# Attention bias tables exponentiated in the projection stage, and output gates computed through tanh

## The chip, the cores and the metric

One Trainium2 chip, eight cores, one program on all of them. Each core has a matrix engine (TensorE, PE; PEld is its weight load), a vector engine (VectorE, DVE), an activation engine (ScalarE, ACT), a general engine (GpSimd, POOL) and a synchronisation engine (SyncE, SP). Each engine runs its own instruction stream in the order in which the program emitted it; engines meet at semaphores. DMAs are issued by SP (its queue is written SPq in the rows) and by POOL (POOLq). The metric is the device time of the slowest of the eight cores, in microseconds.

## The reference

The layer works on 2 sequences of 8192 tokens with 1024 features; each core takes 2048 tokens.

```python
h = rms_norm(x, norm_mix)
q_a, k_a, v_a, q_b, k_b, v_b, g_a, g_b = split(h @ w_in)      # 8 heads of 64; B has 2 key heads
o_a = neighbourhood_attention(rms(q_a), rms(k_a), v_a, rpb)   # softmax(q k / 8 + bias), 8 x 16 window
o_b = sliding_window_attention(rms(q_b), rms(k_b), v_b, sink, t5_table)   # +-128 tokens, T5 bias
y = sigmoid(g_a) * (o_a @ w_branch_a) + sigmoid(g_b) * (o_b @ w_branch_b)
x = x + y @ w_out
h = rms_norm(x, norm_ffn)
x = x + (silu(h @ w_gate) * (h @ w_up)) @ w_down
```

## The kernel before

**Stage one** (projection) handles 20 tiles of 128 tokens in the order 0, 1, 18, 19, 2, 3, ... 17. The first four are halo tiles, which only supply keys and values to neighbours and have two or three groups of matmuls (`kA`, `vA`, and `kvB` for two of them); the other sixteen are the core's own and have nine (also `qA`, `qB` and the gates `g0` to `g3`). The input weights `Win` come in nine DMAs issued by POOL in the order kA, vA, kvB, qA, qB, g0 to g3, of 1024 KB each as stored in bfloat16 (kvB 512 KB). In the loop over positions i, the program emits: loading x of i + 3 (`A_load`, SP); squares and 1/rms of i + 2 (`A_stat`, ACT then two POOL operations); transposes of i + 1 (`A_tx`, PE, then ACT copies them to `hT`); the groups of i (`A_groups`: PE, each evicted by ACT, with DVE reductions of squares for the head norms); then `emit_rstd` of i (two POOL operations, the second a power of 26 columns, L424); then `A_ttr` of i - 1 (PE transposes of the normalised q and k, evicted by DVE and ACT). Within the groups of i stands a hook: DVE normalises q and k of i - 1 (`A_normalize`, which needs `emit_rstd` of i - 1) and scales x of i + 2 (`A_scale`, L396). At i = 1 `late_setup` issues nine small loads of constants on SP and makes DVE wait for the last of them, `sinkexp` (L304). The gates go through `Sigmoid` (L490) into a bfloat16 tensor `gts` in device memory. There are five rotating PSUM banks for the groups.

**Stage two a** (attention) has 128 slots (5 of kind A and 3 of kind B for each of 16 tiles; tiles 2 to 13 first, then the edge tiles 0, 1, 14, 15). A slot is eight score matmuls (L681), an `Exp` on ACT into `PR` (L686), a DVE multiplication by the exponentiated bias table (L696), and eight value matmuls (L714). The tables, 20 pieces of 128x1024, are loaded at the stage's beginning by POOL with a cast from float32 (`tabAsb`, `tabBsb`, over the space of `Win`), in three DMAs that wait for each other; `table_tok` exponentiates each piece in place on ACT before its first use (L624): eight pieces in the first tile's slots, twelve in those of the four edge tiles.

**Stage two b** loads gates back (`gsh`), multiplies them with the two branch products on DVE (L859, L860), adds, transposes, multiplies by `Wout`, adds x (L894), normalises and transposes for the last stage. **Stage three** is the SwiGLU.

Of the kernel before, what the change touches and what calls it, by code (L numbers as in the profile page):

```python
# [6 lines left out]
BF16 = mybir.dt.bfloat16  # L7
AF = mybir.ActivationFunctionType
# [131 lines left out]
def build_program():  # L140
# [45 lines left out]
    w_down = din("w_down", [FF, D])  # L186
    out = nc.dram_tensor("out", [TOK, D], F32, kind="ExternalOutput").ap()
    gts = nc.dram_tensor("gts", [NT, 128, 2048], BF16).ap()

    def at(name, shape, dt, rel):  # L190
        nbytes = int(np.prod(shape[1:])) * (4 if dt == F32 else 2)
# [39 lines left out]
    ssq = [at("ssq%d" % i, [128, 32], F32, o + 128 * i) for i in range(2)]; o += 256  # L231
    rstd = [at("rstd%d" % i, [128, 32], F32, o + 128 * i) for i in range(2)]; o += 256
    identf = at("identf", [128, 128], F32, o); o += 512
    assert o <= CB

    tabAsb = at("tabAsb", [128, 15, 1024], BF16, QKV_END)
# [190 lines left out]
    def A_groups(e, mid_hook=None):  # L427
# [14 lines left out]
        for gi, gname in enumerate(glist):  # L442
            a, bb = col_groups[gname]
            w = bb - a
            n = st["n"]; st["n"] += 1
            bk = n % NGB
            pb = bank(PS_G + bk)
            W("pe", bank_free[bk])
            W("pe", tok_a6[e])
            W("pe", tokW[gname])  # L450
            for c in range(8):
                ins = PE.matmul(pb[:, 0:w], lhsT=hT[b][:, c * 128:(c + 1) * 128], rhs=Win[:, c, a:bb],  # L452
                                start=(c == 0), stop=(c == 7))
            tg_ = ev_g.inc(ins)
            tg_last = tg_
            if gname in ("qA", "kA", "qB", "kvB"):
                m = st["m"]; st["m"] += 1
                s = m % 2
                nh, wn = (2, 128) if gname == "kvB" else (8, 512)
                c0 = NORM_C0[gname]  # L460
                q0 = NORM_OFF[gname]
                W("act", tg_)
                W("act", raw_free[par])
                ACT.activation(out=raw[par][:, q0:q0 + wn], in_=pb[:, 0:wn], func=AF.Copy)  # L464
                if gname == "kvB":
                    W("act", tok_vones)
                    ACT.activation(out=VB[:, e - 1, :, 0:64],
                                   in_=pb[:, 128:256].rearrange("p (h d) -> p h d", d=64), func=AF.Copy)
                W("act", sq_free[s])
                tsq = ev_sq.inc(ACT.activation(out=sq[s][:, 0:wn], in_=pb[:, 0:wn], func=AF.Square))  # L470
                bank_free[bk] = tsq
                W("dve", tsq)
                tred = ev_red.inc(DVE.tensor_reduce(out=ssq[par][:, c0:c0 + nh],  # L473
                                                    in_=sq[s][:, 0:wn].rearrange("p (h d) -> p h d", d=64),
                                                    axis=AX.X, op=ALU.add))
                sq_free[s] = tred
                tred_last = tred
            elif gname == "vA":
                W("act", tg_)
                W("act", tok_vones)  # L480
                tv = ev_sq.inc(ACT.activation(out=VA[:, e, :, 0:64],
                                              in_=pb[:, 0:512].rearrange("p (h d) -> p h d", d=64), func=AF.Copy))
                bank_free[bk] = tv
            else:
                k = int(gname[1])
                gm = st["gm"]; st["gm"] += 1
                s = gm % 2
                W("act", tg_)
                W("act", gsb_free[s])
                tsg = ev_sq.inc(ACT.activation(out=gsb[s][:], in_=pb[:, 0:512], func=AF.Sigmoid))  # L490
                bank_free[bk] = tsg
                W("sp", tsg)
                gsb_free[s] = EV('gst%d' % s).inc(SP.dma_start(out=gts[tt, :, k * 512:(k + 1) * 512], in_=gsb[s][:]), dma=True)
            if gi == hook_at and mid_hook is not None:
                mid_hook()
            if last and gi == 3:
                emit_rstd(e, tred_last)
            if last and gi == 6:
                A_normalize(e)
# [72 lines left out]
    A_scale(ORDER[1])  # L572
    A_tx(ORDER[0])

    def mid_hook(i):
        if i >= 1:
            A_normalize(ORDER[i - 1])
# [2 lines left out]
    for i in range(NE + 1):  # L580
        if i == 1:
            late_setup()
        if i + 3 < NE:
            A_load(ORDER[i + 3])
        if i + 2 < NE:
# [2 lines left out]
            A_tx(ORDER[i + 1])  # L588
        if i < NE:
            A_groups(ORDER[i], (lambda j=i: mid_hook(j)))  # L590
        if i >= 1:
            A_ttr(ORDER[i - 1])

    p1_done = [st["psT2_free"], gsb_free[0], gsb_free[1], tok_lastgrp[ORDER[NE - 1]], tok_lastgrp[ORDER[NE - 2]]]

    W("pool", [tok_lastgrp[ORDER[NE - 1]], tok_lastgrp[ORDER[NE - 2]]])
    tok_tabA = EV("tabA").inc(POOL.dma_start(out=tabAsb[:, 0:5, :].rearrange("p a b -> p (a b)"),
                                             in_=tabA[:, 0:5 * 1024]), dma=True)
    W("pool", tok_tabA)
    tok_tabB = EV("tabB").inc(POOL.dma_start(out=tabBsb[:].rearrange("p a b -> p (a b)"), in_=tabB), dma=True)  # L600
    W("pool", tok_tabB)
    tok_tabE = EV("tabE").inc(POOL.dma_start(out=tabAsb[:, 5:15, :].rearrange("p a b -> p (a b)"),
                                             in_=tabA[:, 5 * 1024:15 * 1024]), dma=True)
    ev_wb = EV("wb")
    W("pool", tok_tabE)
    W("pool", p1_done)
# [3 lines left out]
    W("act", late["sinkld"])  # L610
    tok_sinkexp = EV("sinkexp").inc(ACT.activation(out=sinkexp[:], in_=sinkexp[:], func=AF.Exp))
    ev_te = EV("tabexp")
    tab_ready = {}

    def table_tok(kind, idx):
        key = (kind, idx)
        if key not in tab_ready:
            if kind == "A":
                W("act", tok_tabA if idx < 5 else tok_tabE)
                v = tabAsb[:, idx, :]  # L620
            else:
                W("act", tok_tabB)
                v = tabBsb[:, idx, :]
            tab_ready[key] = ev_te.inc(ACT.activation(out=v, in_=v, func=AF.Exp))  # L624
        return tab_ready[key]
    tabE = {"tok": None, "tokB": None}

    def exp_B_table():
        W("act", tok_tabB)
        tabE["tokB"] = ev_te.inc(ACT.activation(out=tabBsb[:], in_=tabBsb[:], func=AF.Exp))  # L630

    def exp_edge_tables():
        W("act", tok_tabE)
        for k in range(1, 3):
            v = tabAsb[:, 5 * k:5 * (k + 1), :]
            tabE["tok"] = ev_te.inc(ACT.activation(out=v, in_=v, func=AF.Exp))

    ev_S = EV("S")
    ev_add = EV("add")
    ev_exp = EV("exp")  # L640
# [22 lines left out]
    def emit_S(n):  # L663
# [16 lines left out]
            cb = _cbA(h) if kind == "A" else h  # L680
            ins = PE.matmul(pS[:, cb * 128:(cb + 1) * 128], lhsT=lhsT, rhs=rhs, start=True, stop=True)  # L681
        tS = ev_S.inc(ins)
        ttab = table_tok(kind, tabA_index(t_, j) if kind == "A" else tabB_index(t_, j))
        W("act", tS)
        W("act", PR_free[n % 3])
        tE = ev_exp.inc(ACT.activation(out=PR[n % 3][:], in_=pS, func=AF.Exp))  # L686
# [152 lines left out]
    def B_ymm(t_):  # L839
# [3 lines left out]
        for c in range(2):  # L843
# [12 lines left out]
            W("dve", ty)  # L856
            W("dve", tok_gl[(t_, c)])
            W("dve", usb_free[c])
            t1 = ev_cmb.inc(DVE.tensor_tensor(out=usb[c][:], in0=pa, in1=gsh[c][:, 0, :], op=ALU.mult))  # L859
            t2 = ev_cmb.inc(DVE.tensor_tensor(out=pbk, in0=pbk, in1=gsh[c][:, 1, :], op=ALU.mult))  # L860
            gsh_free[c] = t2
            W("dve", t2)
            W("dve", ytok_free[b])
# [17 lines left out]
    def B_x2mm(t_):  # L881
# [9 lines left out]
        yT_free[b] = tx_  # L891
        W("dve", tx_)
        W("dve", tok_xl[t_])
        tr_ = ev_res.inc(DVE.tensor_tensor(out=xt2[b][:], in0=pX, in1=xt2[b][:], op=ALU.add))  # L894
        psX_free[0] = tr_
        W("sp", tr_)
        tok_x2st[t_] = EV('st2_%d' % b).inc(SP.dma_start(out=out[t_ * 128:(t_ + 1) * 128, :], in_=xt2[b][:]), dma=True)
# [205 lines left out]
```

How the kernel before makes its waits and increments, by code:

```python
    def inc(self, ins, dma=False):  # L133
        k = 16 if dma else 1
        ins.then_inc(self.sem, k)
        self.n += k
        return (self, self.n)
# [8 lines left out]
    def W(e, tok):  # L146
        if tok is None:
            return
        if isinstance(tok, list):
            for x in tok:
                W(e, x)
            return
        ev, val = tok
        key = (e, id(ev))
        if waited.get(key, 0) >= val:
            return
        waited[key] = val
        eng[e].wait_ge(ev.sem, val)
```

## Time and profile before

| what | us |
|---|---|
| median of 2 runs | 1137.76 (1137.19 to 1138.33) |
| the profiled execution's own time | 1142.48 |
| its span on the slowest core (core 7) | 1141.4 |
| spans of the eight cores | 1126.9 to 1141.4 |
| busy on core 7: PE, ACT, DVE, POOL | 1023.9, 438.0, 409.1, 150.9 |
| stage one, two a, two b, three, roughly, on core 7 | 0 to 331, 331 to 510, 510 to 680, 680 to 1141 |

The time of an execution is that of its slowest core. A row of the timeline or of the chain gives the start in microseconds from the span's start, the duration, the engine, the line, the operation and the operands; what stands in square brackets is how long the engine was idle before it, and what ended that. A row can stand for several instructions (x8). "Landing" is the time from a DMA's issue until its data are there.

### The profile page before, as it was taken

How to read it: one execution, taken by the hardware profiler on the slowest of the kernel's cores; microseconds unless marked ns; L12 is line 12 of the kernel's file. 1: busy time of each engine (PE TensorE's matmuls, PEld its weight loads, DVE VectorE, ACT ScalarE, POOL GpSimd, SP SyncE). 2: the span in 40 equal slices, each digit the busy share in tenths (PEclk: the TensorE clock that was granted, in tenths of full speed). 3: DMA queues.
4: the chain of work that ended last, by engine and by line, in shares of the span. 5: the costliest groups of instructions: out<-in, count | busy, mean ns of one | idle time of the engine just before them, and what ended most of it. 6: DMA issues, size and time to landing. Idle time of an engine off the chain costs nothing.

```text
span 1141.4 us, 17786 instructions; the slowest of 8 cores (1126.9 to 1141.4 us)
## 1 busy us (share of the span) xinstructions
PE 1023.9 (90%) x6674; PEld 527.0 (46%) x6674; DVE 409.1 (36%) x639; ACT 438.0 (38%) x660; POOL 150.9 (13%) x151
## 2 busy tenths in 40 slices
PE   1479999999957898878887889999999999999998
PEld 0235555455535666654443444444444444444443
DVE  1123344433335677655664652111221112112111
ACT  2345655566548788973433432110111011101110
POOL 4443322333220000000111101000000000000000
PEclk9789999999975556559998999999999999999999
DMA  8992221221146800005997935933000300030002
GB/s 162 173 157 70 70 71 51 71 73 52 34 100 123 149 2 2 2 23 150 243 207 192 244 135 106 178 77 111 19 1 20 111 19 0 20 111 19 1 19 92
DMA packets 49219, 98.67 MB, mean 86 GB/s; under 512 B 4208, under 2 KB 29808, under 8 KB 48752
## 3 DMA queue, kind: packets, MB, share of 16 engines
q0 software_dynamic: 18048, 35.65, 20.1%
q1 hardware_dynamic: 31088, 61.88, 16.2%
q8 instruction: 55, 0.90, 0.3%
q14 instruction: 28, 0.23, 0.1%
HBM read 108.01 MB, written 25.17 MB: 117 GB/s over the span
## 4 chain that ended last, share of the span: by engine, by line
PE 72%; DMA 12%; ACT 5%; issue 5%; DVE 5%; another core or an unknown queue 0%; POOL 0%; DVEq 0%; SPq 0%; ACTq 0%; POOLq 0%
PE ps L452 22%; PE ps L1037 13%; PE ps L974 12%; PE ps L969 12%; ACT PR L686 4%; DMA Win<-w_in 3%; PE ps L888 3%; PE ps L714 2%; DMA gsh<-gts 2%; DMA Wu<-w_up 2%; DMA out<-xt 2%; PE ps L681 2%; DVE PT L696 2%; PE ps L848 1%; PE ps L851 1%
## 5 line engine op out<-in xcount | busy, mean ns | idle before, releaser
L452 PE MATMUL ps<-Win,hT 128*128 128x512 bf16 (+1 forms) x1232 | 261.1, 373 | 23.0 <-DMA Win<-w_in 23.0
L452 PEld LDWEIGHTS ps<-Win,hT 128*128 128x128 bf16 x1232 | 120.9, 99 | 157.9 <-issue 33.4
L979 ACT ACTIVATE sgb<-ps 128x512 f32<-128x512 f32 x88 | 52.5, 597 | 362.1 <-PE ps L974 362.1
L974 PE MATMUL ps<-h2T,Wu 128*128 128x512 bf16 x704 | 166.3, 379 | 1.3 <-DMA Wu<-w_up 1.3
L969 PE MATMUL ps<-h2T,Wg 128*128 128x512 bf16 x704 | 166.3, 379 | 0.0
L1037 PE MATMUL ps<-Wd,uT 128*128 128x512 bf16 x704 | 152.6, 379 | 0.0
L983 DVE TENSOR_TENSOR uT<-ps,sgb 128x512 bf16<-128x512 f32 x88 | 60.9, 692 | 242.2 <-ACT sgb L979 242.2
L686 ACT ACTIVATE PR<-ps 128x1024 bf16<-128x1024 f32 x128 | 129.3, 1023 | 21.8 <-PE ps L681 18.2
L473 DVE TENSOR_REDUCE ssq<-sq 128x8 f32<-128x512 f32 (+1 forms) x70 | 40.8, 583 | 191.7 <-ACT sq L470 191.7
L974 PEld LDWEIGHTS ps<-h2T,Wu 128*128 128x128 bf16 x704 | 68.8, 98 | 84.7 <-issue 1.8
L1037 PEld LDWEIGHTS ps<-Wd,uT 128*128 128x128 bf16 x704 | 69.0, 98 | 83.0
L969 PEld LDWEIGHTS ps<-h2T,Wg 128*128 128x128 bf16 x704 | 68.8, 98 | 82.6
L424 POOL TENSOR_TENSOR rstd<-rstd,mhalf 128x26 f32<-128x26 f32 x20 | 92.5, 4624 | 3.0
L696 DVE TENSOR_TENSOR PT<-PR,tabAsb 128x1024 bf16<-128x1024 bf16 x80 | 54.7, 690 | 36.9 <-ACT PR L686 31.9
L1044 DVE TENSOR_TENSOR x2t<-ps,x2t 128x1024 f32<-128x1024 f32 x16 | 19.6, 1225 | 131.8 <-PE ps L1037 131.8
L888 PE MATMUL ps<-Wout,yTb 128*128 128x512 bf16 x256 | 57.9, 379 | 3.2 <-ACT yTb L878 3.2
L714 PE MATMUL ps<-VA,PT 128*128 128x65 bf16 x640 | 48.1, 239 | 12.7 <-DVE PT L696 11.4
L681 PE MATMUL ps<-QAT,KAT 64*128 64x128 bf16 x640 | 48.0, 300 | 12.0 <-ACT PR L686 9.4
L490 ACT ACTIVATE gsb<-ps 128x512 bf16<-128x512 f32 x64 | 38.2, 597 | 53.2 <-PE ps L452 51.8
L464 ACT ACTIVATE raw<-ps 128x512 f32<-128x512 f32 (+1 forms) x70 | 36.2, 518 | 48.4 <-PE ps L452 48.4
L714 PEld LDWEIGHTS ps<-VA,PT 128*128 128x128 bf16 x640 | 36.3, 125 | 29.5 <-issue 29.3
L848 PE MATMUL ps<-Wba,oTb 128*128 128x512 bf16 x128 | 35.7, 404 | 9.8 <-ACT oTb L836 9.8
(83 smaller groups left out, 836.7 us busy)
## 6 DMA issues: line engine op xcount, KB each, us to landing
xt<-xe SPq DMA_DIRECT2D x36, 512.0 KB, 5.7
Win<-w_in POOLq DMA_DIRECT2D x8, 1024.0 KB, 48.0
gts<-gsb SPq DMA_DIRECT2D x64, 128.0 KB, 1.7
gsh<-gts SPq DMA_DIRECT2D x32, 256.0 KB, 6.4
out<-xt SPq DMA_DIRECT2D x16, 512.0 KB, 5.7
x2t<-out SPq DMA_DIRECT2D x16, 512.0 KB, 3.5
out<-x2t SPq DMA_DIRECT2D x16, 512.0 KB, 2.6
Wg<-w_gate POOLq DMA_DIRECT2D x8, 704.0 KB, 9.6
```

What stands on the lines that cost most here:

```text
L424: tok_rstd[e] = ev_p.inc(POOL.tensor_tensor(out=rstd[par][:, 0:26], in0=rstd[par][:, 0:26], in1=mhalf[:, 0:26], op=ALU.pow))
L452: ins = PE.matmul(pb[:, 0:w], lhsT=hT[b][:, c * 128:(c + 1) * 128], rhs=Win[:, c, a:bb], start=(c == 0), stop=(c == 7))
L681: ins = PE.matmul(pS[:, cb * 128:(cb + 1) * 128], lhsT=lhsT, rhs=rhs, start=True, stop=True)
L686: tE = ev_exp.inc(ACT.activation(out=PR[n % 3][:], in_=pS, func=AF.Exp))
L696: tA = ev_add.inc(DVE.tensor_tensor(out=PT[n % 3][:], in0=PR[n % 3][:], in1=tb, op=ALU.mult))
L714: ins = PE.matmul(o_ap, lhsT=PT[n % 3][:, cb * 128:(cb + 1) * 128], rhs=rhs, start=(j == 0 and h % 4 == 0), stop=(j == nslot - 1 and h % 4 ...
L888: ins = PE.matmul(pX[:, c * 512:(c + 1) * 512], lhsT=yTb[b][:, k * 128:(k + 1) * 128], rhs=Wout[:, k, c * 512:(c + 1) * 512], start=(k == ...
L969: PE.matmul(pG, lhsT=Wg[:, c, j * 128:(j + 1) * 128], rhs=h2T[:, c, u * 512:(u + 1) * 512], start=(c == 0), stop=(c == 7))
L974: ins = PE.matmul(pU, lhsT=Wuj[:, c, jj * 128:(jj + 1) * 128], rhs=h2T[:, c, u * 512:(u + 1) * 512], start=(c == 0), stop=(c == 7))
L979: tsl = ev_silu.inc(ACT.activation(out=sgb[s_][:], in_=pG, func=AF.Silu))
L983: tu = ev_u.inc(DVE.tensor_tensor(out=uT[:, j, :], in0=pU, in1=sgb[s_][:], op=ALU.mult))
L1037: ins = PE.matmul(pD[:, c * 512:(c + 1) * 512], lhsT=uT[:, j, i * 128:(i + 1) * 128], rhs=Wd[:, j, c * 512:(c + 1) * 512], start=(j == 0), ...
```

## The change

Four things change. (1) In stage one, for every position i of the loop, POOL loads one raw table piece into a staging tile `tstg` (with a cast to bfloat16), ACT exponentiates it in place, and SP stores it to a new tensor `tabx` in device memory. There is one staging tile, so that the load of piece i waits on POOL for the store of piece i - 1. The load is emitted at the head of iteration i, the exponential and the store after the groups of i. (2) At the beginning of stage two a the three table DMAs read `tabx` (bfloat16) instead of the raw tables, after a wait for the store of piece 19; the exponentials in stage two a are gone, and DVE waits for the table DMAs itself. (3) The gates are stored as tanh(g/2). (4) On DVE, L859 and L860 become (gate + 1) times the product, and L894 halves the result as it adds x: `scalar_tensor_tensor` in place of `tensor_tensor`.

```diff
+    tabx = nc.dram_tensor("tabx", [128, 20 * 1024], BF16).ap()
+    tstg = at("tstg", [128, 1024], BF16, o); o += 2048
...
-                tsg = ev_sq.inc(ACT.activation(out=gsb[s][:], in_=pb[:, 0:512], func=AF.Sigmoid))
+                tsg = ev_sq.inc(ACT.activation(out=gsb[s][:], in_=pb[:, 0:512], func=AF.Tanh, scale=0.5))
...
+    def table_load(g):
+        src = tabA[:, g * 1024:(g + 1) * 1024] if g < 15 else tabB[:, (g - 15) * 1024:(g - 14) * 1024]
+        W("pool", stg["free"])
+        stg["ld"] = EV('tld').inc(POOL.dma_start(out=tstg[:], in_=src), dma=True)
+
+    def table_exp_store(g):
+        W("act", stg["ld"])
+        t_ex = ev_tex.inc(ACT.activation(out=tstg[:], in_=tstg[:], func=AF.Exp))
+        W("sp", t_ex)
+        stg["free"] = EV('tst').inc(SP.dma_start(out=tabx[:, g * 1024:(g + 1) * 1024], in_=tstg[:]), dma=True)
+        tok_tabst[g] = stg["free"]
...
     for i in range(NE + 1):
         if i == 1:
             late_setup()
+        if i < NE:
+            table_load(i)
         if i + 3 < NE:
             A_load(ORDER[i + 3])
...
             A_groups(ORDER[i], (lambda j=i: mid_hook(j)))
+            table_exp_store(i)
         if i >= 1:
             A_ttr(ORDER[i - 1])
...
+    W("pool", tok_tabst[19])
     tok_tabA = EV("tabA").inc(POOL.dma_start(out=tabAsb[:, 0:5, :].rearrange("p a b -> p (a b)"),
-                                             in_=tabA[:, 0:5 * 1024]), dma=True)
+                                             in_=tabx[:, 0:5 * 1024]), dma=True)
...
-        ttab = table_tok(kind, tabA_index(t_, j) if kind == "A" else tabB_index(t_, j))
+        if kind == "A":
+            ttab = tok_tabA if tabA_index(t_, j) < 5 else tok_tabE
+        else:
+            ttab = tok_tabB
...
-            t1 = ev_cmb.inc(DVE.tensor_tensor(out=usb[c][:], in0=pa, in1=gsh[c][:, 0, :], op=ALU.mult))
+            t1 = ev_cmb.inc(DVE.scalar_tensor_tensor(out=usb[c][:], in0=gsh[c][:, 0, :], scalar=1.0, in1=pa,
+                                                     op0=ALU.add, op1=ALU.mult))
...
-        tr_ = ev_res.inc(DVE.tensor_tensor(out=xt2[b][:], in0=pX, in1=xt2[b][:], op=ALU.add))
+        tr_ = ev_res.inc(DVE.scalar_tensor_tensor(out=xt2[b][:], in0=pX, scalar=0.5, in1=xt2[b][:],
+                                                  op0=ALU.mult, op1=ALU.add))
```

## Rows read from the trace of the kernel before

**Rows 1.** Chain that ended last, in order of time: start us, us, what.

```profile
38.78 3.47 PE ps L452 x8
...
89.34 14.69 PE ps L452 x72
105.20 14.69 PE ps L452 x72
...
326.17 11.15 DMA tabAsb<-tabA
```

**Rows 2.** Timeline of all engines from 0 to 95 us: start us, us, what.

```profile
13.68 0.78 SPq L300 DMA_DIRECT2D gtmp<-qna  x1
13.93 5.33 POOL L320 DMA_DIRECT2D Win<-w_in  x6
...
19.45 0.57 SPq L302 DMA_DIRECT2D sinkexp<-sink  x1
...
34.19 0.16 DVE L304 SCALAR_TENSOR_TENSOR qsA<-gtmp 128x1 f32<-128x1 f32 x1 [6.64 <-DMA sinkexp<-sink]
...
42.40 0.60 ACT L481 ACTIVATE VA<-ps 128x512 bf16<-128x512 f32 x1 [16.83 <-PE ps L452]
...
42.90 1.05 ACT L380 ACTIVATE junk<-xt 128x1024 bf16<-128x1024 f32 x1
...
48.95 5.31 POOL L424 TENSOR_TENSOR rstd<-rstd,mhalf 128x26 f32<-128x26 f32 x1
...
85.91 2.76 PE L452 MATMUL ps<-Win,hT 128*128 128x512 bf16 x16 [1.86 <-DMA Win<-w_in]
...
88.51 0.39 PE L543 MATMUL ps<-ident,qn 128*128 128x128 bf16 x4
```

**Rows 3.** DMA issues by line: count, KB each, median us to landing.

```profile
gts<-gsb SPq DMA_DIRECT2D x64, 128.0 KB, 1.7
...
out<-xt SPq DMA_DIRECT2D x16, 512.0 KB, 5.7
x2t<-out SPq DMA_DIRECT2D x16, 512.0 KB, 3.5
...
tabAsb<-tabA POOLq DMA_DIRECT2D x1, 2560.0 KB, 19.0
...
tabAsb<-tabA POOLq DMA_DIRECT2D x1, 1280.0 KB, 11.2
```

**Rows 4.** Groups by line and form: busy us, mean ns, idle before.

```profile
L424 POOL TENSOR_TENSOR rstd<-rstd,mhalf 128x26 f32<-128x26 f32 x20 | 92.5, 4624 | 3.0
...
L396 DVE SCALAR_TENSOR_TENSOR hb<-xt,rsx,gvec 128x1024 bf16<-128x1024 f32 x20 | 25.6, 1279 | 9.7 <-POOL rsx L387 9.7
...
L859 DVE TENSOR_TENSOR usb<-ps,gsh 128x512 f32<-128x512 f32 x32 | 21.9, 685 | 22.0 <-DMA gsh<-gts 12.7 <-PE ps L851 9.3
...
L894 DVE TENSOR_TENSOR xt<-ps,xt 128x1024 f32<-128x1024 f32 x16 | 19.6, 1222 | 6.4 <-PE ps L888 6.4
...
L624 ACT ACTIVATE tabAsb<-tabAsb 128x1024 bf16<-128x1024 bf16 x15 | 15.8, 1053 | 5.1 <-DMA tabAsb<-tabA 5.1
...
L611 ACT ACT_TABLE_LOAD x1 | 1.3, 1283 | 0.0
```

**Rows 5.** Timeline from 322 to 372 us: the first and the twelfth slot's value matmuls.

```profile
340.38 0.60 PE L714 MATMUL ps<-VA,PT 128*128 128x65 bf16 x8 [0.25 <-DVE PT L696]
...
360.14 0.62 PE L714 MATMUL ps<-VA,PT 128*128 128x65 bf16 x8
```

**Rows 6.** Stretches of the attention stage, line L686 alone: start:end, length, busy (count), clock.

```profile
402.10:433.90 31.80, 26.62 (x26) 0.50 0.01 2
460.20:507.40 47.20, 34.84 (x35) 0.50 0.01 2
```

**Rows 7.** Stretches: length, busy (count) of PE, PEld, DVE, ACT, POOL, then clock.

```profile
89.30:310.90 221.60, 221.60 (x1296) 114.62 (x1294) 86.70 (x151) 131.27 (x264) 75.58 (x54) 1.00 0.20 63
...
620.90:668.10 47.20, 42.61 (x282) 22.09 (x280) 31.39 (x41) 20.10 (x25) 5.89 (x13) 1.00 0.87 230
```

More of the change, by code:

```diff
@@ L573, in build_program @@
     A_tx(ORDER[0])
+    stg = {"free": None}
+    ev_tex = EV("tex")
+    tok_tabst = {}
+    def table_load(g):
[8 more added lines that the diff above has]
+        tok_tabst[g] = stg["free"]
     def mid_hook(i):
@@ L596, in build_program @@
     W("pool", [tok_lastgrp[ORDER[NE - 1]], tok_lastgrp[ORDER[NE - 2]]])
+    W("pool", tok_tabst[19])
     tok_tabA = EV("tabA").inc(POOL.dma_start(out=tabAsb[:, 0:5, :].rearrange("p a b -> p (a b)"),
-                                             in_=tabA[:, 0:5 * 1024]), dma=True)
+                                             in_=tabx[:, 0:5 * 1024]), dma=True)
     W("pool", tok_tabA)
-    tok_tabB = EV("tabB").inc(POOL.dma_start(out=tabBsb[:].rearrange("p a b -> p (a b)"), in_=tabB), dma=True)
+    tok_tabB = EV("tabB").inc(POOL.dma_start(out=tabBsb[:].rearrange("p a b -> p (a b)"),
+                                             in_=tabx[:, 15 * 1024:20 * 1024]), dma=True)
     W("pool", tok_tabB)
     tok_tabE = EV("tabE").inc(POOL.dma_start(out=tabAsb[:, 5:15, :].rearrange("p a b -> p (a b)"),
-                                             in_=tabA[:, 5 * 1024:15 * 1024]), dma=True)
+                                             in_=tabx[:, 5 * 1024:15 * 1024]), dma=True)
     ev_wb = EV("wb")
@@ L612, in build_program @@
     ev_te = EV("tabexp")
[L613 to L636, printed above, removed]
     ev_S = EV("S")
@@ L858, in B_ymm @@
             W("dve", usb_free[c])
-            t1 = ev_cmb.inc(DVE.tensor_tensor(out=usb[c][:], in0=pa, in1=gsh[c][:, 0, :], op=ALU.mult))
-            t2 = ev_cmb.inc(DVE.tensor_tensor(out=pbk, in0=pbk, in1=gsh[c][:, 1, :], op=ALU.mult))
+            t1 = ev_cmb.inc(DVE.scalar_tensor_tensor(out=usb[c][:], in0=gsh[c][:, 0, :], scalar=1.0, in1=pa,
+                                                     op0=ALU.add, op1=ALU.mult))
+            t2 = ev_cmb.inc(DVE.scalar_tensor_tensor(out=pbk, in0=gsh[c][:, 1, :], scalar=1.0, in1=pbk,
+                                                     op0=ALU.add, op1=ALU.mult))
             gsh_free[c] = t2
```

## The prediction

> **What bounds the kernel now.** I read the chain that ended last in order of time first. It stands on PE's projection matmuls from 89 us: each of the core's own tiles takes 14.69 us of matmuls and the next starts 15.86 us after the last one [rows 1]. Over that stretch PE is busy all of the time at full clock, ACT 131.3 of 221.6 us (14 tiles: 9.4 us of 15.86) and POOL 75.6 (5.4 us a tile) [rows 7]. So an exponential of 1.05 us per tile on ACT has room there. Before 89 us the limit is another: the timeline shows PE waiting for pieces of Win, the last time until 85.91 us, and the first own tile's groups end at 88.5 us [rows 2]. The four halo tiles have done their work by then, hidden behind that load. In attention the chain waits for tabA, issued at 326.17 us and 11.15 us long [rows 1]; then two regimes follow. Where no table piece is exponentiated there are 26 slots in 31.8 us, 1.22 us each, with PE at half clock; in the edge tiles, with 12 pieces beside them on ACT, 35 slots take 47.2 us, 1.35 each, at the same clock [rows 6]. After that PE is the limit again: in four tiles of stage two b it is busy 42.6 of 47.2 us at full clock [rows 7].
>
> The profiled execution took 1142.5 us (span 1141.4); the median of the other runs is 1137.8. I work out differences on the profile and add them to the median.
>
> **The exponentials taken out of attention: a gain of 11 us.** Edge tiles: 35 slots at 1.22 us would be 42.8 us in place of 47.2, a gain of 4.4. First tile: before, the first slot's value matmuls start at 340.38 us and the twelfth's at 360.14 [rows 5], since each slot has an exponential of a table piece before it on ACT and the B tables come late. After, the first scores are already exponentiated when tabA lands; if it lands at the same 337.3 us, the first value matmuls start some 0.9 us later at 338.2, the twelfth 11 x 1.22 us after that, plus some 1.5 us of waiting for tabB: 353.1. That is 7 us earlier. The bounds of both together: nothing (if another wait takes its place), and all 20 exponentials, 20 x 0.95 = 19 us (their 1.05 [rows 4], overlapped by a tenth).
>
> **The start of attention: no change.** tabA's load now waits for the last store: the last gate's eviction (0.6), the exponential (1.05) and the store come between, some 4 us after 326.17. The store of 256 KB lies between 1.7 us (128 KB of gates) and 5.7 (512 KB of output) [rows 3]; I take 2.4. The load then has half the bytes to read. The two casting loads, 1280 KB in 11.2 us and 2560 in 19.0, make 3.4 us plus 6.1 per 1000 KB [rows 3]; with half the variable part it is 7.3 us. That is 330.1 + 7.3 = 337.4, where it was. Bounds: 3.5 us (512 KB without a cast) to 11.2, so -4 to +4. In a sentence by itself: the Trainium skill, "DMA: Bandwidth & Descriptors", section on the anatomy of a DMA, fits 2.0 us plus bytes by 436 GB/s, which makes 5.0 us of this load and the sum 2.3 us less; the two casting loads here are far above that fit (5.0 and 8.0).
>
> **The start of the kernel: a loss of 47 us.** This term decides. POOL issues the first table load right behind the six Win loads that start at 13.93 us [rows 2], on the same queue. As the last Win piece arrives at 85.9 us, although it was issued before 19.3, I let the table piece follow it: 256 KB at 6.1 us per 1000 KB, 87.5 us. ACT's wait for it stands right behind the last eviction of tile 0, which ends at 43.0 us; the square of the fourth tile, which before started at 42.90 us [rows 2], is now behind that wait, and so is every eviction of the remaining halo tiles. Nothing hides that: 44 us of ACT's stream stand still, and with them PE, after one more tile's groups.
> Then the halo tiles run one by one, with further waits in line:
> - exp(0) ends at 88.6. SP, which waited for it, issues the store (0.4) and only then the nine small loads of `late_setup`, which took it from 13.68 to 20.02 us [rows 2]: now until 95.2. DVE waits for the last one. Before, that one landed at 34.2 us, 14.7 after its issue, under the full load of Win [rows 2]; now the queues are nearly empty. Bounds 1.7 (a small store) to 14.7; I take 4, nearer to the store: 98.8.
> - DVE then does the reductions of tile 1, normalises tile 0 and scales the fourth tile (1.28 us [rows 4]): 102.
> - PE transposes and runs the three groups of tile 18: 14.69 us are eight groups of 512 columns and one of 256, 1.73 a group, so 4.3, plus 1.7 because the first group after an idle time takes 3.47 us [rows 1]: 108.7; eviction and reduction: 110. Meanwhile tables 1 and 2 have come (POOL issues the latter at 105.9, after the power of tile 1), each some 5 us (3.4 + 1.6) after its issue.
> - POOL's two operations for tile 18, half a microsecond and 5.3 us for the power [rows 2], end at 115.8. Behind it on POOL stand the issue of the fourth table load (0.6) and the statistics of the second own tile (0.8). DVE scales that tile at 117.2 to 118.5, PE transposes it, and since PE does these transposes ahead of the groups of the first own tile, these start at 119.2. They need 14.69 + 1.7: 135.6 in place of 88.5.
> That is 47 us. Bounds: 40 (sink load in 1.7 us, power 4.6, groups warm) and 58 (sink load at 14.7).
>
> **The own tiles: nothing.** ACT has 10.5 of 15.86 us to do. POOL waits for the store of the tile before in parallel with its power operation (store about 2.4 us after the exponential; the power takes 4.6 on average, up to 5.3 [rows 2, 4], after the last reduction), so the wait costs no time of its own; the load then lands some 12 us after a tile's end and its exponential is due 17 us after it. If this cover is gone, see the third rival. Moved on SP: the store stands ahead of the next x load, which has a whole tile of slack.
>
> **Gates: nothing.** Same size, same bytes. L859 and L860 take 0.69 us and L894 1.22; the nearest scalar_tensor_tensor, L396 with 1024 columns, takes 1.28 against 1.22 [rows 4], so some 0.05 us more for each of five per tile, 0.25 x 16 = 4 us of DVE at most. DVE is busy 31.4 of 47.2 us where PE is busy 42.6 [rows 7], so I take 0; bounds 0 and 4. ACT's table loads are weighed at one place: the trace shows one of 1.28 us ahead of the attention's first exponential [rows 4], so Sigmoid and Exp are not in one set. The Trainium skill, "ScalarE: Activation LUTs", section on table sets, puts tanh into the set of exp, by which that load goes and none is added; the trace of before has no Tanh and can't show it. That load lies in the wait for tabA, so by that rule the sum stays.
>
> **Sum:** 47 - 11 + 0 = +36 us, 1137.8 + 36 = 1174 us (1178.5 for a profiled execution).
>
> **Rivals.**
> (a) The table piece does not wait for Win: if the DMA engines serve both loads side by side, exp(0) comes within the 44 us in which the halo tiles wait anyway. The start then costs 0 to 10 us, and the gain of 11 stands: 1127 to 1137, not slower than before. It decides if the first piece lands before about 55 us. For it: 16 engines with a queue each. Against it: POOL has one queue, and the last Win piece arrives some 67 us after its issue [rows 2]. 0.09.
> (b) Tanh and Exp are in different sets. Then each position has two more table loads of 1.28 us: hidden in the own tiles (9.4 + 1.05 + 2.6 = 13.1 of 15.86), exposed in the four halo positions, +10: 1184. 0.05. By the page's 2.66 us for a whole switch it would be 15.8 of 15.86 us, still just hidden.
> (c) The chain load, exponential, store, load does not fit into an own tile, because loads take twice as long beside the x loads and gate stores. Then each tile is 1 to 2 us longer: +16 to +32, 1190 to 1206. Against it: 5 us of slack. 0.07.
> (d) The halo tiles recover faster than I think (small loads land at once, POOL's power overlaps): a start loss of 25 to 38 and 1152 to 1165. Within 2% below 1160. 0.14.
> The forecast has 0.65.
>
> **Range and chances.** About 2% (23 us) is what a measurement of this kernel can tell from no change. The forecast's own range is +40 - 19 to +58 - 4, 1159 to 1192. To hold 8 in 10 I stretch it to 1152 for (d) and end at 1192. Faster by over 2% needs the start for nothing and all 19 us and more: 0.03. Within 2%: the rest of (a), half of (d) and some of the forecast's lower end, 0.16. Slower: 0.81.
>
> **What would show it.** Right: ACT idle from about 43 to 87 us, released by the staging tile's load; PE idle with it; DVE's L304 waiting until some 99 us; the second own tile's groups starting near 137 us and 15.86 us apart from then on; no exponential of tables in attention, the edge tiles at 1.22 us a slot at half clock; only two or three ACT table loads. Wrong: a first table piece that lands long before the last Win piece; own tiles more than 15.86 us apart; a clock of PE in attention that rises over the whole stage once ACT is relieved, by which up to 0.25 us a slot would come on top of the gain, and the time end below my range.

## The result, and the profile after

The changed kernel takes 1158.4 us (median of 11 runs) against 1139.2 (10 runs); the ratio is 1.0149, with a 95% interval of 1.0117 to 1.018. The medians are of all runs, while the ratio is that of the means (1156.0 and 1139.1 us) without the executions in which a die ran at a lower clock than usual, as some do of either kernel. So the change costs some 17 us, where +36 was forecast. The profiled execution took 1155.7 us, its slowest core (core 1) 1154.6.

The chain of the changed kernel, in order of time (start us, us, what), answers to [rows 1]:

```profile
104.14 16.37 PE ps L454 x72
121.19 14.69 PE ps L454 x72
137.05 14.69 PE ps L454 x72
...
359.22 2.01 DMA tabx<-tstg
361.79 6.33 DMA tabAsb<-tabx
368.67 7.58 DMA tabBsb<-tabx
```

The first own tile's groups end at 104.14 + 16.37 = 120.5 us; before they ended at 88.5 [rows 2]. From then on tiles stand 15.86 us apart, as before [rows 1]. tabA's load is no longer the first link after the projection: it stands behind the last store of the staging tile (L590 on SP), which takes 2.0 us in the chain.

The stretch of one own tile (length, then busy us and counts of PE, PEld, DVE, ACT, POOL, then the clock), beside [rows 7]:

```profile
137.05:152.91 15.86, 15.86 (x94) 8.19 (x93) 6.33 (x12) 10.19 (x21) 6.02 (x5) 1.00 0.38 101
```

ACT is busy 10.2 us of 15.86 and POOL 6.0, PE all of the time: the exponential is hidden here. The timeline of the first 150 us shows where the time went (start us, us, what, in brackets the idle time before and its releaser), beside [rows 2]:

```profile
19.23 0.62 POOL L584 DMA_DIRECT2D tstg<-tabA  x1
...
30.46 0.60 ACT L483 ACTIVATE VA<-ps 128x512 bf16<-128x512 f32 x1 [7.14 <-PE ps L454]
...
72.50 1.06 ACT L588 ACTIVATE tstg<-tstg 128x1024 bf16<-128x1024 bf16 x1 [41.44 <-DMA tstg<-tabA]
...
73.63 0.33 SPq L590 DMA_DIRECT2D tabx<-tstg  x1
...
78.99 0.57 SPq L304 DMA_DIRECT2D sinkexp<-sink  x1
...
80.93 1.06 ACT L588 ACTIVATE tstg<-tstg 128x1024 bf16<-128x1024 bf16 x1 [3.46 <-DMA tstg<-tabA]
81.96 0.16 DVE L306 SCALAR_TENSOR_TENSOR qsA<-gtmp 128x1 f32<-128x1 f32 x1 [56.67 <-DMA sinkexp<-sink]
...
89.08 0.61 POOL L584 DMA_DIRECT2D tstg<-tabA  x1
...
94.68 5.52 POOL L426 TENSOR_TENSOR rstd<-rstd,mhalf 128x26 f32<-128x26 f32 x1
...
103.98 16.54 PE L454 MATMUL ps<-Win,hT 128*128 128x512 bf16 x72
104.06 1.06 ACT L588 ACTIVATE tstg<-tstg 128x1024 bf16<-128x1024 bf16 x1 [3.20 <-DMA tstg<-tabA]
```

ACT evicts tile 0's values until 31.1 us and then stands still for 41.4 us, until the staging tile's first load lands, which POOL had issued at 19.23 us. DVE's constants (L306) come at 82.0 us, because SP issues their loads behind the first store. The exponentials of the four halo positions follow at 72.5, 80.9, 93.3 and 104.1 us; between the later ones stand the loads that POOL issues behind its power operation (one at 89.08, then the power at 94.68 ahead of the next). The first own tile's groups start at 104.0.

The DMA issues (count, KB, median us to landing), beside [rows 3]; the first line is of the kernel before, the others of the changed one:

```profile
Win<-w_in POOLq DMA_DIRECT2D x8, 1024.0 KB, 48.0
...
Win<-w_in POOLq DMA_DIRECT2D x8, 1024.0 KB, 31.8
...
tabx<-tstg SPq DMA_DIRECT2D x20, 256.0 KB, 2.7
...
tstg<-tabA POOLq DMA_DIRECT2D x15, 256.0 KB, 4.0
...
tabAsb<-tabx POOLq DMA_DIRECT2D x1, 1280.0 KB, 6.3
```

Win's pieces land 31.8 us after their issue in the median; before it was 48.0. The load of 256 KB takes 4.0 us and its store 2.7; tabA takes 6.3 where the cast took 11.2 [rows 3]. These two are of the slowest cores; over the eight cores it is 6.2 to 8.2 us (mean 6.9) where it was 11.2 to 14.1 (mean 12.5).

In attention the slots that line L687 counts (length, busy and count, clock), beside [rows 6]; the second stretch holds the last 38 slots, the edge tiles' 32 among them:

```profile
378.20:473.30 95.10, 80.94 (x82) 0.75 0.35 72
473.30:517.20 43.90, 37.83 (x38) 0.69 0.01 2
```

The last slots take 43.9 / 38 = 1.16 us each, where they took 1.35; the granted clock is a mixture of its two levels in both stretches (0.75 and 0.69), where the stretches of [rows 6] stood at half clock. And the three changed DVE instructions of stage two b by form (busy us, mean ns, idle before), beside [rows 4]:

```profile
L862 DVE SCALAR_TENSOR_TENSOR ps<-gsh,ps 128x512 f32<-128x512 bf16 x32 | 22.1, 689 | 0.0
L860 DVE SCALAR_TENSOR_TENSOR usb<-gsh,ps 128x512 f32<-128x512 bf16 x32 | 21.8, 681 | 23.4 <-DMA gsh<-gts 14.1 <-PE ps L852 9.2
...
L897 DVE SCALAR_TENSOR_TENSOR xt<-ps,xt 128x1024 f32<-128x1024 f32 x16 | 19.5, 1219 | 7.5 <-PE ps L891 7.4
```

They take 689, 681 and 1219 ns, no more than their predecessors (690 for the old L860, 685 for L859, 1222 for L894).

Stages of all kernels of this study, each number the mean of the eight cores, worked out from the same trace events: the landing of the last piece of Win, the end of the fourth gate's eviction (near the end of the first own tile), the last matmul of the projection, the first matmul with `w_ba` (stage two b begins), the first with `w_gate` (stage three begins), and the span.

```
kernel              Win in   own 1   proj. ends   two b   three   span
before                82.3    85.3        322.4   508.1   671.6   1133.5
after                 71.3   120.3        357.4   523.7   684.7   1146.5
own_tiles             81.8    85.3        322.4   490.9   652.3   1114.8
own_late4             82.2    85.0        322.2   491.0   655.5   1118.1
before_late4          84.8    87.8        324.9   511.2   675.0   1137.6
gates_only            81.4    84.5        321.7   508.8   673.5   1136.1
own_14                80.8    84.2        321.6   485.9   646.5   1108.1
after_xbeside         78.5   127.7        364.8   533.2   695.1   1157.1
before_raw_tables     83.2    86.3        323.5   497.3   658.6   1120.3
after_sigmoid         73.2   124.1        361.2   531.3   693.4   1154.9
halo_sp               90.1    93.8        331.2   497.9   659.9   1121.1
after_late4           71.2   114.0        351.0   517.0   679.4   1141.1
```

Of the change: +35.0 us at the end of the projection, already there at the first own tile; then attention is 166.3 us long in place of 185.7, a gain of 19.4, and stage two b 2.5 shorter. The spans' mean is 13.0 us longer.

### The profile page after: what moved, and what is told of

It reads as the page before. It is cut to its first block, busy times and chain, and to the rows that moved or that the text cites. A ratio compares the mean times of both kernels' runs of the same rounds, so it can differ in the third digit from the quotient of the medians.

```text
span 1154.6 us, 17865 instructions; the slowest of 8 cores (1139.3 to 1154.6 us)
## 1 busy us (share of the span) xinstructions
PE 1006.6 (87%) x6674; PEld 514.2 (45%) x6674; DVE 407.6 (35%) x639; ACT 432.9 (37%) x659; POOL 162.5 (14%) x171
## 4 chain that ended last, share of the span: by engine, by line
PE 67%; DMA 12%; DVE 5%; issue 5%; ACT 4%; another core or an unknown queue 4%; SPq 1%; POOL 1%; DVEq 0%; ACTq 0%; POOLq 0%
PE ps L454 21%; PE ps L1041 13%; PE ps L978 12%; PE ps L973 12%; DMA gsh<-gts 4%; ACT PR L687 3%; DMA out<-xt 3%; DMA Wu<-w_up 2%; DMA Win<-w_in 2%; PE ps L891 2%; DVE PT L697 2%; PE ps L715 2%; PE ps L679 1%; PE ps L545 1%
## 5 line engine op out<-in xcount | busy, mean ns | idle before, releaser
L978 PE MATMUL ps<-h2T,Wu 128*128 128x512 bf16 x704 | 166.3, 379 | 1.4 <-DMA Wu<-w_up 1.4
L973 PE MATMUL ps<-h2T,Wg 128*128 128x512 bf16 x704 | 166.3, 379 | 0.0
L687 ACT ACTIVATE PR<-ps 128x1024 bf16<-128x1024 f32 x128 | 126.7, 1023 | 27.6 <-PE ps L679 24.5
L545 PE MATMUL ps<-ident,qn 128*128 128x128 bf16 x226 | 16.7, 226 | 53.1 <-DVE qn L526 50.9
L715 PE MATMUL ps<-VA,PT 128*128 128x65 bf16 x640 | 42.6, 222 | 12.8 <-DVE PT L697 11.9
L715 PEld LDWEIGHTS ps<-VA,PT 128*128 128x128 bf16 x640 | 32.1, 114 | 26.8 <-issue 24.6
L679 PE MATMUL ps<-QAT,KAT 64*128 64x128 bf16 x640 | 40.7, 263 | 3.6 <-DVE QBT L555 1.6
## 6 DMA issues: line engine op xcount, KB each, us to landing
Win<-w_in POOLq DMA_DIRECT2D x8, 1024.0 KB, 31.8
```

What stands on the lines that cost most here:

```text
L715: ins = PE.matmul(o_ap, lhsT=PT[n % 3][:, cb * 128:(cb + 1) * 128], rhs=rhs, start=(j == 0 and h % 4 == 0), stop=(j == nslot - 1 and h % 4 ...
L973: PE.matmul(pG, lhsT=Wg[:, c, j * 128:(j + 1) * 128], rhs=h2T[:, c, u * 512:(u + 1) * 512], start=(c == 0), stop=(c == 7))
L978: ins = PE.matmul(pU, lhsT=Wuj[:, c, jj * 128:(jj + 1) * 128], rhs=h2T[:, c, u * 512:(u + 1) * 512], start=(c == 0), stop=(c == 7))
```

## Experiments

Theory A: the whole loss is ACT standing still in the halo positions, since the first table load waits behind the weights on POOL's queue, and what follows from that; the own tiles hide the work, and attention gains. Theory B, the rival: the round trip through the staging tile costs in every tile. Why the weights came 11 us earlier than I had assumed was open (theories C and D), and why attention gained 19 us and not 11 (E and F).

**1. Table work at the own tiles only (`own_tiles`).** The staging tile and the pieces are 1280 columns wide, so that 16 pieces hold the tables.

```diff
...
-        if i < NE:
-            table_load(i)
+        if 4 <= i < NE:
+            table_load(i - 4)
...
-            table_exp_store(i)
+            if i >= 4:
+                table_exp_store(i - 4)
```

> The changed kernel, with the 20 table pieces cut into 16 of 1280 columns and handled at the sixteen own tiles only; the four halo positions load, exponentiate and store nothing. Theory A (the whole loss is ACT standing still in the halo positions behind the first table load; in the own tiles the work is hidden): own tiles stay 15.86 us apart, the first own tile ends near 88 us as before the change, attention keeps its gain of 19 us, 1118 to 1124 us. Theory B (the round trip of load, exponential and store costs in every own tile, or contention does): tiles longer than 15.86 us, 1139 us or more.

Measured: 1130.3 us, ratio 0.9858 (0.9787 to 0.9928) to before. The chain of its slowest core:

```profile
85.58 14.69 PE ps L454 x72
101.44 14.69 PE ps L454 x72
...
323.83 2.35 DMA tabx<-tstg
326.73 9.57 DMA tabAsb<-tabx
```

The first full block of groups (the second own tile's) starts at 85.6 us, before the change at 89.3 [rows 1]; the spacing is 15.86. In the table above the projection ends at 322.4 us as before, and attention is 168.5 us long. Theory A holds: with the halo positions left alone the start costs nothing, and the gain of attention remains. B falls. The time is above the expected stretch, but the kernel before was slower on that chip too (1145.7, where the expectation started from 1137.8); the ratio agrees with the expectation.

**2. The constants later (`own_late4`, `before_late4`).** In both kernels the nine small loads go from position 1 to 4:

```diff
-        if i == 1:
+        if i == 4:
             late_setup()
```

> As the kernel with table work at the own tiles only, and the nine small loads of constants with DVE's wait for them moved from position 1 to position 4 of the loop, behind the halo tiles. Theory C (the small loads slow down the weight loads beside them; that is why the weights came 13 us earlier in the changed kernel, where these loads stood behind the first exponential): the last weight piece lands before 76 us, the first own tile ends near 80 us, 1110 to 1114 us. Theory D (the weights came earlier because fewer x loads and gate stores ran beside them): no change from the kernel without the move, 1118 to 1124 us.

> The kernel before the change, with the nine small loads and DVE's wait for them moved from position 1 to position 4 of the loop; nothing else. Theory C (small loads slow the weight loads): the second weight piece lands near 28 us and not 30 to 38, the last before 76 us, 1128 to 1133 us. Theory D (x loads and gate stores do): last weight piece still at 79 to 86 us, 1136 to 1141 us.

Measured: own_late4 1127.6 us, 0.9844 (0.979 to 0.9897), against 0.9858 without the move; before_late4 1144.65 us at best (four runs, up to 1244.8, too scattered for a ratio) against 1140.5 at best for the kernel before beside it, its profiled span 1143.6 us on the slowest core against 1141.4. The last piece of Win lands at 82.2 and 84.8 us, not before 76, and in before_late4 the second piece at 30.6 to 32.7 us, not near 28. Theory C falls: the small loads are not what slowed the weights.

**3. x loads beside the weights (`after_xbeside`).**

```diff
+    dx = at("dx", [128, 4, D], F32, 0)
...
         if i + 3 < NE:
             A_load(ORDER[i + 3])
+        if i == 0:
+            for q_ in range(4):
+                dx_tok = EV('dx').inc(SP.dma_start(out=dx[:, q_, :], in_=xe[(4 + q_) * 128:(5 + q_) * 128, :]), dma=True)
+            W("dve", dx_tok)
```

> The changed kernel with four loads of 512 KB of x added at position 0, into space that is not yet used, beside the weight loads; their data are not used. Theory D (the weights came 13 us earlier because the x loads of later tiles stood still): the last weight piece lands near 78 us and not 71, the first exponential waits until then, 1163 to 1168 us. Rival (x loads do not slow the weights; the writing of gates or the engines' own traffic did): last weight piece still at 71 us, 1156 to 1161 us.

Measured: 1164.6 us, 1.0206 (1.015 to 1.0263). The timeline of its first 90 us:

```profile
14.28 2.58 SPq L608 DMA_DIRECT2D dx<-xe  x4
...
79.80 1.06 ACT L589 ACTIVATE tstg<-tstg 128x1024 bf16<-128x1024 bf16 x1 [40.39 <-DMA tstg<-tabA]
```

ACT's wait now ends at 79.8 us. In the means the last piece of Win lands 7.2 us later than in the changed kernel, and the projection ends 7.4 later. Theory D holds: four loads of 512 KB cost the weight load 7.2 us. The DMA issues of the kernel before up to 86 us (first two lines) and of the changed kernel up to 72 us (last two):

```profile
xt<-xe SPq DMA_DIRECT2D x8, 512.0 KB, 9.2
...
gts<-gsb SPq DMA_DIRECT2D x3, 128.0 KB, 5.0
...
xt<-xe SPq DMA_DIRECT2D x4, 512.0 KB, 8.4
...
tstg<-tabA POOLq DMA_DIRECT2D x1, 256.0 KB, 53.2
```

Before, eight x loads and three gate stores are issued while the weights load; after, four x loads and no gate store. So four x loads more account for 7.2 of the 11.0 us by which the weights came earlier, and 3.8 stay with the gate stores and with what was not tried. The last line is the first table piece: 256 KB that land 53.2 us after their issue, behind the weights.

**4. Attention without the exponentials, all else as before (`before_raw_tables`).**

```diff
...
-            tab_ready[key] = ev_te.inc(ACT.activation(out=v, in_=v, func=AF.Exp))
+            tab_ready[key] = tok_tabB if kind == "B" else (tok_tabA if idx < 5 else tok_tabE)
```

> The kernel before the change without the 20 exponentials of the bias tables: the raw tables are multiplied in; loads, cast and waits of the tables as before, waited for by DVE. Theory E (relieving ACT is worth 11 us, as predicted; the rest of the 19 us gained in attention is the smaller table load and an earlier start): 1127 to 1130 us, first table product at the same distance from the last group (16 us), edge slots at 1.22 us. Theory F (relieving ACT alone is worth 15 us or more, because PE's clock rises with it): 1120 to 1125 us, edge slots at 1.15 us or less and a higher granted clock there.

Measured: 1132.3 us, 0.9896 (0.9855 to 0.9936). The edge tiles on the slowest core, in a stretch of 40 slots (length, then busy us and counts of PE, PEld, DVE, ACT, POOL, then the clock):

```profile
451.30:498.40 47.10, 40.52 (x632) 29.44 (x629) 35.23 (x65) 40.32 (x40) 0.00 (x0) 0.62 0.01 2
```

47.1 / 40 = 1.18 us a slot, at a clock of 0.62. Attention takes 497.3 - 323.5 = 173.8 us, 11.9 less than before. In parts (means of the eight cores, us, from the same kind of trace events as in the table above; a product is DVE's multiplication by the table, and the last row is PE's granted clock as a share of full speed):

```
                                          before   before_raw_tables   after
last group of the projection to tabA's issue  0.6         0.6            4.4
tabA's load                                  12.5        13.4            6.9
its landing to the first table product        2.2         0.1            0.1
start of the first to end of the 12th        20.3        18.3           15.7
12th to 96th product                        101.9       100.0           97.6
96th to 128th product (edge tiles)           43.2        36.5           36.6
128th product to stage two b                  5.0         4.9            5.0
clock of PE in the edge tiles                0.54        0.79           0.76
```

In size 11.9 lies between the theories, nearer to E. Of the signs, those of F are seen in the edge tiles: 1.15 us a slot in the mean and not 1.22, at a clock of 0.67 to 0.95 on the eight cores, where it was 0.50 to 0.62. Only the 20 exponentials differ between these two kernels, so taking them off ACT raised the clock there (0.54 to 0.56 in the three kernels of this study with the exponentials, 0.76 to 0.89 in the nine without); by which mechanism no run shows. The 11.9 us are no sharper than 1 to 2 us: the same load of tabA took 12.5 us in the trace of before and 14.0 in two other kernels that load it so, and their attention is 186.4 and 187.2 us long, not 185.7. The other 7.5 us of the 19.4 come with the smaller table loads and with the stretch between the first and the edge tiles. The distance from the projection's last matmul to the end of the first table product is 16.0 us before, 14.7 with raw tables and 12.1 in the changed kernel.

**5. The gates alone, and the tables alone (`gates_only`, `after_sigmoid`).**

The first edit is `gates_only` against the kernel before, the second `after_sigmoid` against the changed kernel. The three DVE instructions of stage two b go with the gates in both, as in the change, and are left out here.

```diff
-                tsg = ev_sq.inc(ACT.activation(out=gsb[s][:], in_=pb[:, 0:512], func=AF.Sigmoid))
+                tsg = ev_sq.inc(ACT.activation(out=gsb[s][:], in_=pb[:, 0:512], func=AF.Tanh, scale=0.5))
...
-                tsg = ev_sq.inc(ACT.activation(out=gsb[s][:], in_=pb[:, 0:512], func=AF.Tanh, scale=0.5))
+                tsg = ev_sq.inc(ACT.activation(out=gsb[s][:], in_=pb[:, 0:512], func=AF.Sigmoid))
...
```

> The kernel before the change with the gates alone changed: tanh in place of sigmoid on ACT, scalar_tensor_tensor in place of tensor_tensor on DVE in stage two b. Theory A (the gates are neutral): 1137 to 1142 us, L859 and L860 within 0.06 us of before, two table loads on ACT instead of three. Rival: the longer DVE instructions lie on the path of stage two b, up to 4 us slower, or stage two b gains the 2.5 us seen between the traces.

> The changed kernel with Sigmoid gates and tensor_tensor as before the change: only the tables are computed early. Theory A (tanh shares the table set of exp; with Sigmoid each own tile switches twice, hidden in 3 to 4 us of ACT's room per tile): 32 or more table loads of 1.28 us in the projection, own tiles still 15.86 us apart, 1156 to 1162 us. Rival (the switches are exposed): own tiles longer than 15.86 us, 1175 us or more.

Measured: gates_only 0.9987 (0.9958 to 1.0016), no difference. after_sigmoid 1163.2 us, 1.019 (1.0124 to 1.0256), against 1.0149 for the change as it is. All table loads of the changed kernel (first two lines), and those of after_sigmoid in the projection (busy us, mean ns, idle before):

```profile
L382 ACT ACT_TABLE_LOAD x1 | 1.3, 1283 | 8.2 <-DMA xt<-xe 8.2
L983 ACT ACT_TABLE_LOAD x1 | 1.3, 1283 | 1.4 <-PE ps L978 1.4
...
L492 ACT ACT_TABLE_LOAD x16 | 20.5, 1283 | 1.4 <-PE ps L454 1.2
L588 ACT ACT_TABLE_LOAD x16 | 20.5, 1283 | 0.3
```

32 switches of 1.28 us, two at each own tile and none at the halo positions, which have no gates. From the first own tile's gates to the end of the projection it takes 237.1 us, and 237.1 in the changed kernel too: they are hidden in the own tiles. 3.8 us are lost by the first own tile (1.9 of them in a later landing of Win), and the first table product comes 2.8 us later after the projection (14.9 against 12.1 us): 1.6 of them by a later issue of tabA, as the last piece's exponential stands behind a table load, and 1.2 in tabA's load itself. The ratio's interval overlaps that of the change, so this difference is small or none.

**6. The halo pieces loaded by SP (`halo_sp`).**

```diff
...
-        W("pool", stg["free"])
-        stg["ld"] = EV('tld').inc(POOL.dma_start(out=tstg[:], in_=src), dma=True)
+        if g < 4:
+            stg["ld"] = EV('tlq').inc(SP.dma_start(out=tst32[:, g, :], in_=src), dma=True)
+        else:
+            W("pool", stg["free"])
+            stg["ld"] = EV('tld').inc(POOL.dma_start(out=tstg[:], in_=src), dma=True)
...
```

> The changed kernel with the raw table pieces of the four halo positions loaded by SP, uncast, into four places of their own, in place of POOL's queue behind the weights; exponentials, stores and everything else as changed. Theory A (the 35 us are lost because the first piece stands behind the weights on POOL's queue): the first exponential ends before 50 us, the halo tiles hide under the weight load again, which four more loads of 512 KB make 5 to 8 us longer; first own tile's gates done near 92 us, 1122 to 1132 us. Rival (the chain of load, exponential, store and the constants behind it costs by itself, wherever the load stands): first own tile at 105 us or later, 1140 us or more.

Measured: 1132.2 us, 0.9919 (0.9891 to 0.9947). The first two exponentials in the timeline:

```profile
35.00 1.05 ACT L595 ACTIVATE tstg<-tst 128x1024 bf16<-128x1024 f32 x1
...
54.85 1.06 ACT L595 ACTIVATE tstg<-tst 128x1024 bf16<-128x1024 f32 x1 [13.81 <-DMA tst<-tabA]
```

The first is at 35.0 us and not 72.5, the others still wait for their loads beside the weights (13.8 us at the second), but under the weight load, which four more loads make 8 us longer (90.1 us). The first own tile's gates end at 93.8 us in the mean. So load, exponential and store at the same positions cost 8.5 us by the first own tile in place of 35, and 7.8 of them are the later landing of Win. The edit changes one more thing: with a place of their own, the four loads no longer wait for the store of the piece before. Before the first exponential there is no store to wait for, so its 72.5 us in place of 35.0 comes from the queue; the cast, which goes with POOL's queue, doesn't explain it, as such a load takes 4.0 us at the own tiles. Theory A again; the median lies just above what was expected.

**7. The changed kernel with the constants later (`after_late4`).** The edit is that of 2.

> The changed kernel with the nine small loads of constants and DVE's wait for them moved from position 1 to position 4. Theory A (the constants, which SP issues only after the first exponential, hold DVE some 4 us longer than the eviction of tile 1 does, as the trace shows 82 against 78 us): first own tile's gates some 4 us earlier, 1152 to 1157 us. Rival (POOL's power and the second and third table load set the pace of the halo positions anyway): no change, 1156 to 1161 us.

Measured: 1153.2 us, 1.0071 (1.0038 to 1.0104). In its timeline:

```profile
72.95 1.06 ACT L588 ACTIVATE tstg<-tstg 128x1024 bf16<-128x1024 bf16 x1 [40.82 <-DMA tstg<-tabA]
...
78.23 0.70 DVE L526 TENSOR_TENSOR qn<-raw,rstd 128x512 bf16<-128x512 f32 x1
...
99.22 16.54 PE L454 MATMUL ps<-Win,hT 128*128 128x512 bf16 x72
```

DVE's normalisation comes at 78.2 us in place of 82.9 and the first own tile starts at 99.2 in place of 104.0; in the means 6.3 us are won. This part of the loss came from SP's queue, where the constants stood behind the first store.

**8. A version that is faster than both (`own_14`).** 14 pieces of up to 1536 columns at own tiles 1 to 14, so that the last store has long landed when attention begins.

```diff
...
-        if i < NE:
-            table_load(i)
+        if 4 <= i < 18:
+            table_load(i - 4)
...
```

> The changed kernel with the tables cut into 14 pieces of up to 1536 columns, handled at own tiles 1 to 14 only, so that neither the halo positions nor the end of the projection wait for them. Theory A (the loss is the halo positions' wait; the last store's wait at the start of attention costs 3.7 us more): tabA is issued 0.9 us after the last group as before the change and not 4.7, attention begins some 4 us earlier than in the kernel with 16 pieces, 1114 to 1126 us. Rival: the load of tabA, not its issue, sets the start, no difference from the kernel with 16 pieces (ratio 0.986 to before).

Measured: 1119.0 us against 1145.1, ratio 0.9802 (0.9764 to 0.9841). At the start of attention:

```profile
321.51 0.62 POOL L624 DMA_DIRECT2D tabAsb<-tabx  x1 [0.96 <-PE ps L454]
...
328.97 1.90 DVE L702 TENSOR_TENSOR PT<-PR,tabAsb 128x1024 bf16<-128x1024 bf16 x3 [3.32 <-ACT PR L692]
```

tabA is issued 0.96 us after the last group and the first table product starts 7.5 us later. The first product ends 9.4 us after the projection in the mean, against 14.2 with 16 pieces and 16.0 before. Between 16 and 14 pieces, 4.2 us come from the earlier issue of tabA and 0.7 from its load: the issue sets the start, not the load alone. The intervals of the two ratios (0.9802 and 0.9858) overlap; what the step from 16 to 14 pieces gave is read from the traces.

## Why the prediction was right in its direction and wrong in its size

**The start of the kernel, +47 forecast, +35.0 measured.** The chain was as predicted, link by link: ACT's wait behind tile 0, SP's constants behind the first store, DVE's wait for them, the power on POOL ahead of the next load. From the first exponential to the end of the first own tile I had 135.6 - 87.5 = 48.1 us; the trace shows 120.5 - 72.5 = 48.0. No link is off by much more than 2 us, though the agreement to 0.1 us is luck: the constants landed some 2 us sooner than I had them, and later links took that back. The step that failed is the one before: "As the last Win piece arrives at 85.9 us, ... I let the table piece follow it ... 87.5 us". ACT had it at 72.5. I took the weights' arrival from a trace in which x loads and gate stores run beside them, but the same wait that stops ACT stops those too. Experiment 3 shows the price of four x loads, 7.2 us of the 11.0. The core I read also stood late: Win landed at 85.8 us there, at 82.3 in the mean. I had bounds for the constants and for the power, and none for this term.

**Attention, -11 forecast, -19.4 measured.** That taking the exponentials off ACT shortens attention was right, and 11.9 us in experiment 4 is near the 11 forecast, but that nearness is luck in part, for the shares differ. The step that failed is the slot of "1.22 us each, with PE at half clock". I read it on the slowest core, number 7, whose clock between the first and the edge tiles was 0.53, where the other seven had 0.65 to 0.89, and I held it fixed.

- The edge tiles gave 6.6 us and not 4.4. In the changed kernel the cores at a clock of 0.62 there took 1.19 to 1.20 us a slot, near my 1.22, and those at 0.95 took 1.11; in the mean the clock rose from 0.54 to 0.76. This is the sign of being wrong that I had named, in one part of the stage.
- The stretch between the first and the edge tiles, which I put at nothing, gave 4.3 us. No engine's instruction there was changed; only the last table load, which runs beside its beginning, is shorter (17.9 us before, 10.3 after). It takes 97.6 to 100.0 us in the nine kernels without the exponentials and 100.9 to 101.9 in the three with them; the clock is a mixture in all of them and differs from core to core. What raised it there was not tried.
- The first tile with its start gave 8.5 us (to the end of the twelfth product) and not 7. "The start of attention: no change" was nearly right: tabA was issued 3.9 us later, as forecast, and its load took 5.6 us less (12.5 to 6.9 in the mean), where I had 3.9 less.

**The own tiles, 0 forecast,** and nothing lost: 15.86 us each, with 10.2 us of ACT and 6.0 of POOL. **The gates, 0 forecast,** and 0.9987 measured; the DVE instructions didn't grow by the 0.05 us that bounded them. The 2.5 us that stage two b is shorter don't come from the gates by that run; all kernels lie between 160.6 and 164.7 us there. The three with exponentials in attention take 163.5 to 164.7, eight of the nine without them 160.6 to 162.4; the cause was not tried.

**The sum:** 47 - 11 = +36 became 35.0 - 19.4 - 2.5 = +13.1 in the means (13.0 by the spans) and +17 us in the timed ratio: the profiled execution of before (1142.5 us) lies 3.4 above the mean behind the ratio, that of after (1155.7) on it. Both large terms were missed on the same side: 12 us at the start and 8 in attention. The ends of the range, +40 - 19 and +58 - 4, leave out bounds that the terms had: with the -4 of the start of attention the lower end is +17, and the upper end takes off a gain of 4 where the bound was nothing.

**The rivals.** (a), the table piece served beside the weights, didn't happen: ACT's exponential started at 72.5 us, 1.3 us after the last weight piece had landed (71.2 on that core), though the piece was issued at 19.2. (b) didn't happen either: with tanh there are only two table loads in the trace, with Sigmoid 34. Its +10 us for the halo positions was a slip in any case, since halo tiles have no gates; experiment 5 shows no switch there. The rule of the Trainium skill, "ScalarE: Activation LUTs", section on table sets, that tanh and exp share a set, agrees with that trace: no load stands between the gates and the exponentials. (c) is excluded by the spacing of 15.86 us. (d), a faster recovery with a start loss of 25 to 38, has the size that was measured, but by another cause than the one that I gave it.

## What to carry to other kernels

Work that is moved into an earlier stage is free only where the stage's queues are free as well: the table piece that was issued behind the weights on the same queue arrived 1.3 us after the last of them, and an in-order engine that waits for it holds everything emitted behind. Place such work from the first position at which its inputs can be there; here leaving the four halo positions free of table work turned +1.5% into -1.4%, and keeping the last store off the stage boundary as well took 4.8 us more off the start of attention (-2.0%). And when an engine is predicted to stand still, the transfers that it would have caused stand still too: the time of a load read beside them is no longer that load's time. Last, a clock read on the slowest core is not the clock of all cores.

## What the runs showed of the hardware that I had not expected

Four loads of 512 KB from SP's queue delay 8.5 MB of weights (as stored) on POOL's queue by 7.2 us, and four table pieces of 512 KB in `halo_sp` by 7.8. A load of 1280 KB (as stored) takes 12.5 us in the mean with a cast from float32 and 6.9 without. The Trainium skill, "DMA: Bandwidth & Descriptors", section on the anatomy of a DMA, has a fit by which I estimate 5.0 us for either, counting the bytes as stored; the traces don't agree with it, and the measurements decide. Taking the exponentials off ACT raised PE's granted clock in the edge tiles from 0.54 to 0.79 in the mean. `scalar_tensor_tensor` with a PSUM operand took 681 to 689 ns for 512 columns, `tensor_tensor` 685 to 690: the second operation added no time that these rows show.
